# RWKV-7 recurrence on eight cores: rows and values loaded apart, the carried factor moved, new ticks

## The chip, the cores and the metric

One Trainium2 chip, 8 cores. Each core runs the same program; it gets the window of tokens that ends with its own 256 and computes those 256 rows of the output. The time is the device time of the slowest core, in microseconds (us). Engines: PE (TensorE), DVE (VectorE), ACT (ScalarE), POOL (GpSimd), SP (SyncE, whose queue issues the DMAs).

## The reference

One layer (DEPTH = 1) on 2048 tokens of 1024 numbers: RMS norm, RWKV-7 time mixing with 16 heads of 64, then a gated feed-forward part with a causal convolution. The part that matters here is the recurrence of each head with its 64x64 state:

```
def rwkv7_step(state, inp):
    r, w, k, v, a, b = inp
    sa = jnp.einsum('bhij,bhj->bhi', state, a)
    state = state * w[:, :, None, :] + sa[..., None] * b[:, :, None, :] + v[..., None] * k[:, :, None, :]
    y = jnp.einsum('bhij,bhj->bhi', state, r)
    return state, y
```

Its y goes through a norm per head (mean, variance, eps 64e-5), gets a bonus term and a gate, and then the output projection.

## The kernel before

Three stages precede the recurrence: projections of keys and values for all tokens of the window, which leave per chunk of 128 tokens a block of "rows" (a, b, k, decays) and of "values" in DRAM, and the projections of the own tokens, which leave `own_rows` (r, gate, bonus). `finish_tokens` follows it.

`recur` (line 1388) walks 16 chunks (`NI`). A chunk is solved by a triangular inverse. The 8 pairs of heads are split in two groups g = 0, 1 of 4 pairs (8 heads). For each chunk i and group g the steps are, with the engine that takes each PE result out of PSUM:

- inverse chain (bank `INV`): `b` attends a with b (PE), DVE writes it under a mask into `att_b` (L1785), POOL multiplies `att_b` into `tT16` (L1567, `begin_inverse`), ACT copies it to `m16` (L1679), POOL makes the rest `m_lo` (L1573); `t` transposes (PE, ACT); then for m = 2, 4, ..., 64 `u{m}` (PE, ACT), `w{m}` and `wT{m}` (PE, DVE for most, ACT for w32 and wT64).
- solve chain (bank `SOL`): `k` (PE, DVE into `att_k`), `tok` (PE, ACT), `rhs_k` (PE, with the values), `rhs` (PE with the carried state `z`, ACT), `z0`, `r0`, `d0`, `r1` (PE, ACT), `d1` (PE, DVE; POOL adds `x_sum` for it after `d0`), `zn` (PE; DVE adds the old state).
- After `zn` of chunk i-1, `next_state(i)` on DVE makes the factor `fac` (L1746: end decay of rows i-1 times start decay of rows i) and the carried state `zc` (L1751). POOL spreads it into `z` (L1586) at tick `tok` of chunk i, and PE reads it in `rhs`.
- In the last three chunks (13 to 15, `FIRST` = 13) the output is made too: `rb`, `rk` (PE, DVE into `att_rb`, `att_rk`), `Y` (PE, ACT), `centred` and `var` (PE, ACT), two reciprocals on DVE, gating on POOL.

Order: every engine runs its own instruction stream in order. All streams are written by one loop, `all_steps`, which counts ticks. A chunk's inverse has 64 ticks (`PERIOD`), group 1 runs 32 ticks behind group 0 (`OFFSETS`). `inverse_at`, `solve_at` and, for chunks with output, `solve_full_at` say at which tick of the period a step is written. The solve of chunk i-1 is written in period i; the names of `GATHER` in that table belong to chunk i itself. Ticks are no times: they only fix the order, and semaphores do the waiting. In each chain a step is issued on PE when the fill before the last one has been taken (`wait_before`) and when its inputs are there (`wait_taken`).

Loads: rows and values are double-buffered (`i % 2`). SP's `load(i, g)` (L1641, L1643) waits until chunk i-2 is done with the buffer (`zn`, or `Y` with output) and until `fac` of chunk i-1 is made, and both DMAs count on one semaphore, so `wait_rows` waits for both. Before chunk 2's loads, SP waits for the own rows to be stored and loads them in three DMAs of 1536 KB into `owns` (L1656).

Of the kernel before, what the change touches and what calls it, by code (L numbers as in the profile page):

```python
# [9 lines left out]
u32 = mybir.dt.uint32  # L10
f32r = mybir.dt.float32r
ALU = mybir.AluOpType
# [36 lines left out]
CREDIT = 64  # L49
# [9 lines left out]
SA, SB, SK, SM, SE = 0, 128, 256, 384, 385  # L59
# [1308 lines left out]
class RecurSignals:  # L1368
    NG = 2
# [18 lines left out]
def recur(nc, k, a, late, masks, rows_first, vals_first, signals, own_stored, scratch, v_dram, own_rows, gated, later):  # L1388
# [6 lines left out]
    NG = 2  # L1395
# [5 lines left out]
    NI = NCH  # L1401
# [33 lines left out]
    with ExitStack() as c:  # L1435
# [25 lines left out]
            signals.sum_ready, signals.fac_ready, signals.zc_ready, signals.z_ready)  # L1461
        yn_ready, ya_ready, gated_ready, yg_ready = (
            signals.yn_ready, signals.ya_ready, signals.gated_ready, signals.yg_ready)
        owns_loaded = [sem(f"owns_loaded{n}") for n in range(OC)]
        cleared = sem("cleared"); cleared_u = sem("cleared_u"); cleared_state = sem("cleared_state"); cleared_late = sem("cleared_late")

        def wait_taken(eng, g, i, name):

            if (i, name) in nth_took:
                eng.wait_ge(took[taker[i, name]][chain_of[name]][g], CREDIT + nth_took[i, name])  # L1470
# [10 lines left out]

        def wait_rows(eng, g, i):

            eng.wait_ge(rows_loaded[i % 2][g], CREDIT + 32 * (i // 2 + 1))

        def wait_owns(eng, i):
            eng.wait_ge(owns_loaded[i - FIRST], 16)
# [8 lines left out]
        def wait_late(eng, g):  # L1496
# [1 line left out]

        inverse_at = {"b": 0, "m16": 8, "t": 13, "u2": 14, "w2": 16, "wT2": 19, "u4": 21, "w4": 24, "wT4": 33,
                "u8": 35, "w8": 41, "wT8": 43, "u16": 44, "w16": 46, "wT16": 47, "u32": 48, "w32": 50, "wT32":
                52, "u64": 55, "wT64": 62}
        solve_at = {"z0": 0, "r0": 7, "d0": 11, "r1": 14, "d1": 17, "zn": 23, "k": 30, "tok": 40, "rhs_k": 45,
                "rhs": 48}
        solve_full_at = {"z0": 0, "r0": 5, "d0": 7, "r1": 12, "d1": 13, "zn": 14, "rb": 16, "rk": 21, "Y": 31,
                "centred": 36, "var": 38, "k": 43, "recip0": 44, "tok": 45, "rhs_k": 49, "recip1": 54, "rhs":
                55}
        PERIOD = 64
        GATHER = ("k", "tok", "rhs_k", "rhs")  # L1510
        OFFSETS = (0, 32)
        at_tick = lambda table: [[name for name, t in table.items() if t == tick] for tick in range(PERIOD)]
        inverse_steps, solve_short, solve_full = at_tick(inverse_at), at_tick(solve_at), at_tick(solve_full_at)

        def all_steps(do):

            for n in range(PERIOD * (NI + 1) + OFFSETS[-1]):
                for g in range(NG):
                    i, at = divmod(n - OFFSETS[g], PERIOD)
                    if 0 <= i < NI:  # L1520
                        for name in inverse_steps[at]:
                            do(name, i, g)
                for g in range(NG):
                    i, at = divmod(n - OFFSETS[g], PERIOD)
                    if 0 <= i <= NI:
                        for name in (solve_full if full(i - 1) else solve_short)[at]:
                            of = i if name in GATHER else i - 1
                            if 0 <= of < NI:
                                do(name, of, g)

        of_pair = lambda g: slice(g * GP, (g + 1) * GP)
        by_head = lambda b: b.rearrange("p (h t) -> p h t", t=HD)
# [21 lines left out]
        with nc.Block() as block:  # L1554
# [78 lines left out]

            @block.sync
            def _(sp):
                def load(i, g):

                    u = i % 2
                    wait_filled(sp, g, i - 2, "Y" if full(i - 2) else "zn")
                    sp.wait_ge(fac_ready[g], CREDIT + max(0, i - 1))  # L1640
                    sp.dma_start(rows[u][:, of_pair(g), :], scratch[i, of_pair(g), :, :].rearrange("p q r -> q p r"))\  # L1641
                      .then_inc(rows_loaded[u][g], 16)
                    sp.dma_start(vals[u][:, of_pair(g), :].rearrange("t p d -> t (p d)"), v_dram[i, :, g * GP * P:(g + 1) * GP * P])\  # L1643
                      .then_inc(rows_loaded[u][g], 16)

                def reuse(i):
                    for g in range(NG):
                        sp.wait_ge(yg_ready[g], CREDIT + 2 * (i - FIRST + 1))
                    if i - FIRST in late.WO_SLOTS:
                        late.load_wo(nc, sp, a, i - FIRST)  # L1650

                for i in range(NI):
                    if i == 2:
                        sp.wait_ge(own_stored, 16)
                        for n in range(OC):
                            sp.dma_start(owns[n], own_rows[n, :, :, :].rearrange("p q r -> q p r"))\  # L1656
                              .then_inc(owns_loaded[n], 16)
                    for g in range(NG):
                        if i > 0:
                            load(i, g)  # L1660
                    if i == FIRST - 1:
                        late.load_wo(nc, sp, a, SLOTS - 1)
                    if i - 2 >= FIRST:
                        reuse(i - 2)
                for i in range(max(FIRST, NI - 2), NI):
                    reuse(i)
# [57 lines left out]
            def _(dve):  # L1724
# [4 lines left out]
                def grow(g, m, table, mask, b, part):  # L1729
# [7 lines left out]
                        last = V.tensor_scalar(table[down, :, across], got, 1.0, None, ALU.mult)  # L1737
                    last.then_inc(took["dve"][INV][g], 1)

                def next_state(i, g):  # L1740


                    wait_rows(dve, g, i)
                    if i == 1:
                        dve.wait_ge(cleared_state, 2 * NG)
                    V.tensor_tensor(fac[g][:, :, :], rows[(i - 1) % 2][:, of_pair(g), SE:SE + 1], rows[i % 2][:, of_pair(g), SM:SM + 1],  # L1746
                                    ALU.mult).then_inc(fac_ready[g], 1)
                    wait_taken(dve, g, i - 1, "zn")
                    dve.wait_ge(fac_ready[g], CREDIT + i)
                    dve.wait_ge(z_ready[g], CREDIT + i - 1)  # L1750
                    V.tensor_tensor(zc[g][:, :, :], zt[g][:, :, :], fac[g][:, :, :].to_broadcast([P, GP, HD]), ALU.mult)\  # L1751
                     .then_inc(zc_ready[g], 1)
# [12 lines left out]
                def do(name, i, g):  # L1765
# [10 lines left out]
                    if name in ("b", "k", "rb", "rk"):  # L1776
# [10 lines left out]
                         .then_inc(took["dve"][chain_of[name]][g], 1)  # L1787
                        if (name, i, g) == ("b", 0, 0):
                            set_up_rest()
                    elif name[0] == "w":  # L1790
                        m = int(name.lstrip("wT"))
                        l = LEVELS.index(m)
# [26 lines left out]
            def _(pe):  # L1819
# [19 lines left out]
                def do(name, i, g):  # L1839
                    if name == "rhs_k":  # L1840
                        if i == 0:
                            wait_set_up(pe)
                        wait_taken(pe, g, i, "tok")
                        b = by_head(banks[g][SOL][:, 0, :])
                        for h in range(GH):
                            T.matmul(b[:, h, :], att_k[g][:, h, :],
                                     vals[i % 2][:, g * GP + h // 2, (h % 2) * HD:(h % 2 + 1) * HD],
                                     start=(h == 0), stop=False, skip_group_check=True)
                        return
# [651 lines left out]
```

## Time and profile before

| | us |
|---|---|
| median of 3 runs (lowest, highest) | 1520.34 (1517.79, 1523.21) |
| profiled execution, its own time | 1517.06 |
| its span on the slowest core (7) | 1515.3 |
| spans of the eight cores | 1495.6 to 1515.3 |
| PE busy, share of the span | 88% |
| DVE, ACT, POOL busy | 64%, 52%, 36% |
| mean granted TensorE clock, cores | 0.958 to 0.970 |

The time is the device's; the span runs from the first to the last instruction of one core. A timeline row tells the start, the duration and, in brackets, how long the engine was idle ahead of it and what released it. A group of matmuls on one row is shown as long as its first start to its last end; as matmuls are pipelined, the next group can start before that end. The recurrence begins at about 690 us, and its last instructions end at about 1256 us.

### The profile page before, as it was taken

The numbers are of one execution on the slowest core, as the hardware profiler recorded it, in microseconds if no ns is written. First come the engines' busy times: TensorE is split into PE (matmuls) and PEld (weight loads), VectorE is DVE, ScalarE is ACT, GpSimd is POOL, SyncE is SP. The second block draws the span as 40 slices with busy tenths as digits, with TensorE's granted clock in tenths as the row PEclk, the third lists the DMA queues.
The fourth block names the chain that finished last, engine by engine and source line by source line (L and its number), as shares of the span: only waits on it lengthen the run. The fifth ranks groups of instructions, "written<-read, shape, count | busy, mean of one in ns | idle before, by whom it ended". The sixth has DMA issues, their size and how long they took to land. (4 is left out here: it accounts for less than half of the span.)

```text
span 1515.3 us, 36597 instructions; the slowest of 8 cores (1495.6 to 1515.3 us)
## 1 busy us (share of the span) xinstructions
PE 1336.9 (88%) x15026; PEld 1185.9 (78%) x15026; DVE 971.4 (64%) x1510; ACT 795.2 (52%) x1439; POOL 551.5 (36%) x484
## 2 busy tenths in 40 slices
PE   1698998989988999896999999999989877799997
PEld 0688887878876788785888888888878755799886
DVE  3238876886789724155676766667656625677776
ACT  3446676666664321333666666666654524444443
POOL 2013323331464421643535344453533420233442
PEclk9799999999999999997999999999999977899999
DMA  4524542454467753277122212123211107256650
GB/s 113 111 57 109 119 101 87 114 124 86 134 156 196 189 165 106 77 234 253 58 75 70 86 58 86 59 85 115 71 58 31 42 29 191 88 177 185 181 167 28
DMA packets 152051, 169.52 MB, mean 112 GB/s; under 512 B 8830, under 2 KB 134990, under 8 KB 151886
## 3 DMA queue, kind: packets, MB, share of 16 engines
q1 hardware_dynamic: 151886, 167.18, 39.0%
q8 instruction: 121, 1.98, 0.5%
q14 instruction: 44, 0.36, 0.1%
HBM read 115.11 MB, written 52.04 MB: 110 GB/s over the span
## 5 line engine op out<-in xcount | busy, mean ns | idle before, releaser
L1567 POOL TENSOR_TENSOR tT<-att_b,masks_memory 128x1024 f16<-128x1024 f32 x32 | 76.2, 2381 | 251.0 <-DVE att_b L1785 251.0
L1731 DVE CAST_PREDICATED t<-masks_memory,bank_inv 128x512 f16<-128x512 uint32 x128 | 90.7, 709 | 114.5 <-PE bank_inv L1913 114.4
L1672 ACT ACTIVATE u<-bank_inv 128x512 f16<-128x512 f32 x192 | 114.7, 598 | 60.8 <-PE bank_inv L1894 50.2
L571 POOL TENSOR_TENSOR arena<-arena 128x256 f32<-128x256 f32 x64 | 52.0, 813 | 236.6 <-ACT arena L712 196.2
L2113 POOL TENSOR_TENSOR w_split<-w_raw,w_split 128x1024 fp32r<-128x1024 f32 x22 | 77.6, 3526 | 165.6 <-ACT w_split L2221 165.6
L1067 PE MATMUL pK<-mix_even,weights 128*128 128x256 f32 x768 | 117.9, 306 | 11.2 <-issue 11.2
L1067 PE MATMUL pK<-mix_odd,weights 128*128 128x256 f32 x768 | 118.8, 307 | 0.9 <-POOL mix_odd L580 0.9
L1067 PEld LDWEIGHTS pK<-mix_even,weights 128*128 128x128 f32 x768 | 105.3, 199 | 15.0 <-issue 11.6
L1067 PEld LDWEIGHTS pK<-mix_odd,weights 128*128 128x128 f32 x768 | 105.2, 198 | 5.0 <-POOL mix_odd L580 1.1
L1731 DVE CAST_PREDICATED tT<-masks_memory,bank_inv 128x512 f16<-128x512 uint32 x128 | 90.6, 708 | 8.2 <-PE bank_inv L1913 8.1
L865 DVE SCALAR_TENSOR_TENSOR mix_raw<-mix_raw,vec,y_both 128x256 f32<-128x256 f32 x128 | 80.1, 690 | 0.6
L1894 PE MATMUL bank_inv<-t,m 128*128 128x64 f16 x1280 | 65.0, 193 | 12.1 <-DVE t L1731 10.1
L2167 PEld LDWEIGHTS bank_f<-y_split,w_split 128*128 128x128 f32 x528 | 67.2, 195 | 9.3 <-DVE w_split L2302 6.8
L580 POOL TENSOR_TENSOR mix_odd<-mix_raw,mix_odd 128x1024 fp32r<-128x1024 f32 x16 | 42.5, 2659 | 84.7 <-ACT mix_odd L653 84.7
L2167 PE MATMUL bank_f<-y_split,w_split 128*128 128x258 f32 x528 | 70.3, 291 | 3.1 <-DVE y_split L2354 1.4
L1672 ACT ACTIVATE res<-bank_sol 128x512 bf16<-128x512 f32 x96 | 57.3, 596 | 25.3 <-PE bank_sol L1918 16.7
L670 ACT ACTIVATE keys_t<-pK 128x256 f32<-128x256 f32 x64 | 24.5, 383 | 85.0 <-PE pK L1067 84.8
L1573 POOL TENSOR_TENSOR m_lo<-att_b,m 128x1024 f16<-128x1024 f32 x32 | 68.2, 2130 | 0.0
L2302 DVE TENSOR_TENSOR w_split<-w_raw,w_split 128x2048 fp32r<-128x2048 f32 x22 | 50.4, 2292 | 27.6 <-ACT w_split L2217 27.6
L859 DVE TENSOR_TENSOR mix_raw<-y_both 128x2048 f32<-128x2048 f32 x16 | 36.6, 2287 | 48.8 <-POOL mix_even L580 27.9
L2173 PE MATMUL bank_f<-y_split,w_split 128*128 128x256 f32 x528 | 67.1, 283 | 0.0
L2184 PE MATMUL bank_f<-w_split,mix_odd 128*128 128x512 f32 x264 | 64.8, 394 | 2.5 <-DVE mix_odd L2383 2.5
(310 smaller groups left out, 3821.6 us busy)
## 6 DMA issues: line engine op xcount, KB each, us to landing
scratch_rows<-arena SPq DMA_DIRECT2D x64, 386.0 KB, 3.9
w_raw<-in_ffn_w_in_dram SPq DMA_DIRECT2D x44, 512.0 KB, 5.4
first_rows<-scratch_rows SPq DMA_DIRECT2D x16, 772.0 KB, 4.5
rows<-scratch_rows SPq DMA_DIRECT2D x16, 772.0 KB, 4.5
w_raw<-in_ffn_w_out_dram SPq DMA_DIRECT2D x22, 512.0 KB, 6.5
xb<-in_x_dram SPq DMA_DIRECT2D x8, 1024.0 KB, 11.4
y_normed<-y_both SPq DMA_DIRECT2D x8, 1024.0 KB, 12.3
y_both<-y_normed SPq DMA_DIRECT2D x7, 1028.0 KB, 9.3
```

Source lines behind the costliest of these rows:

```text
L571: G.tensor_tensor(out_rows[i][:, :, SA:SA + C], kk[i][:, :].rearrange("q (c t) -> q c t", t=C), ex[i][:, PRE, :, 0:C], ALU.mult).then_inc( ...
L865: last = V.scalar_tensor_tensor(out=raw[:, q, :], in0=raw[:, q, :], scalar=k.vec[:, mu + q:mu + q + 1], in1=yT[tile_of(tt)][:, q, 1:T + 1] ...
L1067: mm = T_.matmul(pK[p % 2][:, 0:T], wk[:, x, p, q, :], mix[tt % 2][:, y, q, :], start=(q == 0 and j == 0), stop=(q == KC - 1 and j == 2))
L1567: G.tensor_tensor(tT16[g][i % 2][:, :, :], att_b[g][:, :, :], start[:, :].unsqueeze(1).to_broadcast([P, GH, C]), ALU.mult).then_inc(tT_rea ...
L1573: G.tensor_tensor(m_lo[g][i % 2][:, :, :], att_b[g][:, :, :], m16[g][i % 2][:, :, :], ALU.subtract)\
L1672: nc.scalar.activation(out, in_, ACT.Copy, scale=scale).then_inc(took["act"][chain_of[name]][g], 1)
L1731: V.copy_predicated(halves_of_heads(table, m, part), halves(mask.bitcast(u32), m, part).unsqueeze(1).to_broadcast([P, GH, HC // m, m]), b. ...
L1894: mm = T.matmul(out[:, h, :], m16[g][i % 2][:, h, :], halves(t16[g][:, h, :], m, 0), start=True, stop=True)
L2113: nc.gpsimd.tensor_tensor(split(f % 2, LO, OUT), raw[slot(f)][:, OUT, :], split(f % 2, HI, OUT).bitcast(f32), ALU.subtract).then_inc(w_lo_ ...
L2167: mm = T_.matmul(pg[s][:, 0:TG], split(s, x, GATE)[:, q * P:(q + 1) * P], y2[:, y, q, WN - TG:WN], start=(q == 0 and j == 0), stop=(q == K ...
L2173: mm = T_.matmul(pu[s][:, 0:T], split(s, x, UP)[:, q * P:(q + 1) * P], y2[:, y, q, WN - T:WN], start=(q == 0 and j == 0), stop=(q == KC - ...
L2184: mm = T_.matmul(po[b][half][:, :], act2[s][:, x, b * P:(b + 1) * P], split(s, y, OUT)[:, half * 512:(half + 1) * 512], start=(f == 0 and ...
```

## The change

- `load` is split into `load_rows` and `load_vals`. The rows of chunk i wait for `rhs` of chunk i-2 (`rk` with output), the values still for `zn` (or `Y`). The values get semaphores of their own (`vals_loaded`, not for chunk 0), awaited in `rhs_k`. In SP's queue come rows of both groups, then values of both groups, and only then, at i = 2, the own rows.
- The factor `fac` leaves `next_state` (after `zn`) and is made by `carry_factor` on DVE, right after `b` of the same chunk has been written into `att_b`.
- The tables hold other ticks, and ticks of the solve may be 64 or more: `all_steps` looks back one more period. `z0` goes from tick 0 to 19 of the next period, `zn` from 23 to 47, `k` from 30 to 56, `rhs` from 48 to 76; the inverse's `m16` and `t` come earlier, and `wT4` before the other group's `b`.

The computation is the same.

```diff
@@ -1461,6 +1461,7 @@
             signals.sum_ready, signals.fac_ready, signals.zc_ready, signals.z_ready)
         yn_ready, ya_ready, gated_ready, yg_ready = (
             signals.yn_ready, signals.ya_ready, signals.gated_ready, signals.yg_ready)
+        vals_loaded = [[sem(f"vals_loaded{u}_{g}") for g in range(NG)] for u in range(2)]
         owns_loaded = [sem(f"owns_loaded{n}") for n in range(OC)]
         cleared = sem("cleared"); cleared_u = sem("cleared_u"); cleared_state = sem("cleared_state"); cleared_late = sem("cleared_late")
@@ -1481,7 +1482,14 @@
         def wait_rows(eng, g, i):
-            eng.wait_ge(rows_loaded[i % 2][g], CREDIT + 32 * (i // 2 + 1))
+            eng.wait_ge(rows_loaded[i % 2][g], CREDIT + 16 * (i // 2 + 1) + (16 if i % 2 == 0 else 0))
+
+        def wait_vals(eng, g, i):
+
+            if i == 0:
+                wait_rows(eng, g, 0)
+            else:
+                eng.wait_ge(vals_loaded[i % 2][g], 16 * ((i + 1) // 2))
         def wait_owns(eng, i):
             eng.wait_ge(owns_loaded[i - FIRST], 16)
@@ -1498,35 +1506,36 @@
-        inverse_at = {"b": 0, "m16": 8, "t": 13, "u2": 14, "w2": 16, "wT2": 19, "u4": 21, "w4": 24, "wT4": 33,
-                "u8": 35, "w8": 41, "wT8": 43, "u16": 44, "w16": 46, "wT16": 47, "u32": 48, "w32": 50, "wT32":
-                52, "u64": 55, "wT64": 62}
-        solve_at = {"z0": 0, "r0": 7, "d0": 11, "r1": 14, "d1": 17, "zn": 23, "k": 30, "tok": 40, "rhs_k": 45,
-                "rhs": 48}
-        solve_full_at = {"z0": 0, "r0": 5, "d0": 7, "r1": 12, "d1": 13, "zn": 14, "rb": 16, "rk": 21, "Y": 31,
-                "centred": 36, "var": 38, "k": 43, "recip0": 44, "tok": 45, "rhs_k": 49, "recip1": 54, "rhs":
-                55}
+        inverse_at = {"b": 0, "m16": 2, "t": 8, "u2": 15, "w2": 22, "wT2": 23, "u4": 25, "w4": 29, "wT4": 30, "u8": 33,
+                "w8": 35, "wT8": 36, "u16": 39, "w16": 42, "wT16": 45, "u32": 46, "w32": 52, "wT32": 53, "u64": 56,
+                "wT64": 59}
+        solve_at = {"z0": 19, "r0": 23, "d0": 28, "r1": 37, "d1": 42, "zn": 47, "k": 56, "tok": 65, "rhs_k": 71, "rhs":
+                76}
+        solve_full_at = {"z0": 19, "r0": 23, "d0": 27, "r1": 32, "d1": 34, "zn": 37, "rb": 44, "rk": 48, "Y": 56, "centred":
+                60, "var": 65, "k": 68, "tok": 73, "rhs_k": 77, "recip0": 78, "rhs": 79, "recip1": 81}
         PERIOD = 64
         GATHER = ("k", "tok", "rhs_k", "rhs")
         OFFSETS = (0, 32)
-        at_tick = lambda table: [[name for name, t in table.items() if t == tick] for tick in range(PERIOD)]
+        at_tick = lambda table: [[name for name, t in table.items() if t == tick] for tick in range(2 * PERIOD)]
         inverse_steps, solve_short, solve_full = at_tick(inverse_at), at_tick(solve_at), at_tick(solve_full_at)
         def all_steps(do):
-            for n in range(PERIOD * (NI + 1) + OFFSETS[-1]):
+            for n in range(PERIOD * (NI + 2) + OFFSETS[-1]):
                 for g in range(NG):
-                    i, at = divmod(n - OFFSETS[g], PERIOD)
-                    if 0 <= i < NI:
-                        for name in inverse_steps[at]:
-                            do(name, i, g)
+                    of, at = divmod(n - OFFSETS[g], PERIOD)
+                    for i, tick in ((of - 1, at + PERIOD), (of, at)):
+                        if 0 <= i < NI:
+                            for name in inverse_steps[tick]:
+                                do(name, i, g)
                 for g in range(NG):
-                    i, at = divmod(n - OFFSETS[g], PERIOD)
-                    if 0 <= i <= NI:
-                        for name in (solve_full if full(i - 1) else solve_short)[at]:
-                            of = i if name in GATHER else i - 1
-                            if 0 <= of < NI:
-                                do(name, of, g)
+                    of, at = divmod(n - OFFSETS[g], PERIOD)
+                    for period, tick in ((of - 1, at + PERIOD), (of, at)):
+                        if 0 <= period <= NI:
+                            for name in (solve_full if full(period - 1) else solve_short)[tick]:
+                                i = period if name in GATHER else period - 1
+                                if 0 <= i < NI:
+                                    do(name, i, g)
         of_pair = lambda g: slice(g * GP, (g + 1) * GP)
         by_head = lambda b: b.rearrange("p (h t) -> p h t", t=HD)
@@ -1633,15 +1642,20 @@
             @block.sync
             def _(sp):
-                def load(i, g):
+                def load_rows(i, g):
                     u = i % 2
-                    wait_filled(sp, g, i - 2, "Y" if full(i - 2) else "zn")
+                    wait_filled(sp, g, i - 2, "rk" if full(i - 2) else "rhs")
                     sp.wait_ge(fac_ready[g], CREDIT + max(0, i - 1))
                     sp.dma_start(rows[u][:, of_pair(g), :], scratch[i, of_pair(g), :, :].rearrange("p q r -> q p r"))\
                       .then_inc(rows_loaded[u][g], 16)
+
+                def load_vals(i, g):
+
+                    u = i % 2
+                    wait_filled(sp, g, i - 2, "Y" if full(i - 2) else "zn")
                     sp.dma_start(vals[u][:, of_pair(g), :].rearrange("t p d -> t (p d)"), v_dram[i, :, g * GP * P:(g + 1) * GP * P])\
-                      .then_inc(rows_loaded[u][g], 16)
+                      .then_inc(vals_loaded[u][g], 16)
                 def reuse(i):
                     for g in range(NG):
@@ -1650,14 +1664,16 @@
                         late.load_wo(nc, sp, a, i - FIRST)
                 for i in range(NI):
+                    if i > 0:
+                        for g in range(NG):
+                            load_rows(i, g)
+                        for g in range(NG):
+                            load_vals(i, g)
                     if i == 2:
                         sp.wait_ge(own_stored, 16)
                         for n in range(OC):
                             sp.dma_start(owns[n], own_rows[n, :, :, :].rearrange("p q r -> q p r"))\
                               .then_inc(owns_loaded[n], 16)
-                    for g in range(NG):
-                        if i > 0:
-                            load(i, g)
                     if i == FIRST - 1:
                         late.load_wo(nc, sp, a, SLOTS - 1)
                     if i - 2 >= FIRST:
@@ -1737,14 +1753,18 @@
                         last = V.tensor_scalar(table[down, :, across], got, 1.0, None, ALU.mult)
                     last.then_inc(took["dve"][INV][g], 1)
+                def carry_factor(i, g):
+
+                    wait_rows(dve, g, i)
+                    dve.wait_ge(zc_ready[g], CREDIT + i - 1)
+                    V.tensor_tensor(fac[g][:, :, :], rows[(i - 1) % 2][:, of_pair(g), SE:SE + 1], rows[i % 2][:, of_pair(g), SM:SM + 1],
+                                    ALU.mult).then_inc(fac_ready[g], 1)
+
                 def next_state(i, g):
-                    wait_rows(dve, g, i)
                     if i == 1:
                         dve.wait_ge(cleared_state, 2 * NG)
-                    V.tensor_tensor(fac[g][:, :, :], rows[(i - 1) % 2][:, of_pair(g), SE:SE + 1], rows[i % 2][:, of_pair(g), SM:SM + 1],
-                                    ALU.mult).then_inc(fac_ready[g], 1)
                     wait_taken(dve, g, i - 1, "zn")
                     dve.wait_ge(fac_ready[g], CREDIT + i)
                     dve.wait_ge(z_ready[g], CREDIT + i - 1)
@@ -1787,6 +1807,8 @@
                          .then_inc(took["dve"][chain_of[name]][g], 1)
                         if (name, i, g) == ("b", 0, 0):
                             set_up_rest()
+                        if name == "b" and i > 0:
+                            carry_factor(i, g)
                     elif name[0] == "w":
                         m = int(name.lstrip("wT"))
                         l = LEVELS.index(m)
@@ -1841,6 +1863,7 @@
                         if i == 0:
                             wait_set_up(pe)
                         wait_taken(pe, g, i, "tok")
+                        wait_vals(pe, g, i)
                         b = by_head(banks[g][SOL][:, 0, :])
                         for h in range(GH):
                             T.matmul(b[:, h, :], att_k[g][:, h, :],
```

## Rows read from the trace of the kernel before

**Rows 1.** The page's first line.

```profile
span 1515.3 us, 36597 instructions; the slowest of 8 cores (1495.6 to 1515.3 us)
```

**Rows 2.** Stages: us, busy (count) of PE, PEld, DVE, ACT, POOL; PEclk, DMA, GB/s.

```profile
820.00:880.00 60.00, 56.89 (x1229) 53.34 (x1224) 41.44 (x68) 40.15 (x66) 26.37 (x16) 1.00 0.23 73
1180.00:1240.00 60.00, 49.68 (x736) 40.81 (x738) 33.36 (x38) 21.84 (x38) 18.70 (x21) 0.91 0.06 19
```

**Rows 3.** Timeline of POOL: its product of att_b; start us, us, instruction, [idle before].

```profile
694.02 2.70 POOL L1567 TENSOR_TENSOR tT<-att_b,masks_memory 128x1024 f16<-128x1024 f32 x1 [1.14 <-DVE att_b L1785]
...
722.91 2.37 POOL L1567 TENSOR_TENSOR tT<-att_b,masks_memory 128x1024 f16<-128x1024 f32 x1 [7.85 <-DVE att_b L1785]
...
884.03 2.38 POOL L1567 TENSOR_TENSOR tT<-att_b,masks_memory 128x1024 f16<-128x1024 f32 x1 [8.04 <-DVE att_b L1785]
...
1105.96 2.37 POOL L1567 TENSOR_TENSOR tT<-att_b,masks_memory 128x1024 f16<-128x1024 f32 x1 [8.13 <-DVE att_b L1785]
...
1176.59 2.35 POOL L1567 TENSOR_TENSOR tT<-att_b,masks_memory 128x1024 f16<-128x1024 f32 x1 [3.95 <-DVE att_b L1785]
```

**Rows 4.** Timeline of PE, one half period: b, z0, u8, r0, ...

```profile
881.18 1.06 PE L1835 MATMUL bank_inv<-first_rows 64*128 64x128 f32 x16
882.17 0.41 PE L1826 MATMUL bank_sol<-res,tT 128*128 128x64 bf16 x8
...
882.66 0.39 PE L1894 MATMUL bank_inv<-t,m 128*128 128x64 f16 x8
883.27 0.20 PE L1931 MATMUL bank_sol<-x,m 128*128 128x64 bf16 x1 [0.22 <-ACT x L1672]
...
883.75 1.07 PE L1867 MATMUL bank_sol<-ident,first_rows 128*128 128x128 f32 x8
884.72 0.39 PE L1913 MATMUL bank_inv<-u,tT 128*128 128x64 f16 x8
...
885.90 0.41 PE L1894 MATMUL bank_inv<-t,m 128*128 128x64 f16 x8 [0.32 <-DVE t L1731]
886.56 0.61 PE L1881 MATMUL bank_inv<-masks_memory,tT 128*128 128x128 f16 x8 [0.25 <-POOL tT L1567]
887.00 1.95 PE L1846 MATMUL bank_sol<-first_rows,att_k 128*128 128x64 f32 x16
888.79 0.40 PE L1913 MATMUL bank_inv<-u,tT 128*128 128x64 f16 x8
...
895.82 1.06 PE L1835 MATMUL bank_inv<-rows 64*128 64x128 f32 x16
```

**Rows 5.** Timelines of ACT and DVE around the same b.

```profile
882.62 0.60 ACT L1672 ACTIVATE x<-bank_sol 128x512 bf16<-128x512 f32 x1 [1.73 <-PE bank_sol L1826]
...
882.64 1.31 DVE L1785 COPY_PREDICATED att_b<-masks_memory,bank_inv 128x1024 f32<-128x1024 uint32 x1
883.86 0.71 DVE L1731 CAST_PREDICATED tT<-masks_memory,bank_inv 128x512 f16<-128x512 uint32 x1
```

**Rows 6.** Timelines of POOL and DVE where z and the factor met.

```profile
1137.94 1.06 POOL L1586 TENSOR_TENSOR z<-zc,ones_head 128x512 f32<-128x512 f32 x1
...
1138.45 0.58 DVE L1746 TENSOR_TENSOR fac<-rows,first_rows 128x4 f32<-128x4 f32 x1
1139.12 0.42 DVE L1751 TENSOR_TENSOR zc<-zt,fac 128x256 f32<-128x256 f32 x1
```

**Rows 7.** SP's queue at the start; DMA issues there: count, KB each, us to landing.

```profile
693.44 11.51 SPq L1656 DMA_DIRECT2D w_raw<-own_rows  x3
...
w_raw<-own_rows SPq DMA_DIRECT2D x3, 1536.0 KB, 17.4
```

**Rows 8.** Timeline of PE at the end: last wT64, z0, d1.

```profile
1215.74 0.43 PE L1908 MATMUL bank_inv<-tT,u 64*64 64x64 f16 x8
...
1220.13 0.41 PE L1826 MATMUL bank_sol<-res,tT 128*128 128x64 bf16 x8
...
1227.09 0.41 PE L1826 MATMUL bank_sol<-res,tT 128*128 128x64 bf16 x8 [0.69 <-ACT res L1672]
```

## The prediction

> **What bounds the kernel now.** I read the page first, then the stages, then PE instruction by instruction. The page gives a span of 1515.3 us [rows 1]; the profiled execution took 1517.1, and the median of the runs shown is 1520.3, 3.2 above it. The recurrence runs from about 690 to 1256 us. In a stretch of it PE is busy 56.9 of 60 us, at a granted clock of 1.00, while VectorE has 41 and ScalarE 40 [rows 2]. Only in the last 60 us, where the chains run out of company, does PE fall to 49.7 and the clock to 0.91 [rows 2]. So PE sets the pace, in a written order in which it never overtakes. The two groups of heads alternate: I call 32 ticks a half period. In it every step of a chunk is done once, by one group or the other. It lasts 14.64 us in the steady part (PE's `b` at 881.18 and 895.82) [rows 4], and 26 of them lie between 722.91 and 1105.96, 14.73 on average [rows 3].
>
> Busy is not the same as issuing. A group of eight 64-column matmuls shows 0.40 us, but the next starts 0.245 later (two groups from 882.17 to 882.66) [rows 4]. A wait of 0.22 in the idle column is thus a hole of 0.22 + 0.16 in the issue. The waits of one half period are `r0` on ScalarE (0.22), `u16` on VectorE (0.32) and `t` on POOL (0.25) [rows 4], so holes of 0.38, 0.48 and 0.41, and some 0.25 beside them that no wait shows (`u64` and the like, an estimate). That is 1.5 us, and leaves 13.1 us of pure issue. The change doesn't alter that work, so 1.5 us per half period is all that new ticks can give in the steady part: 26 x 1.5 = 39 us.
>
> **The round trips,** from rows. `z0` at 882.17, taken by ScalarE at 882.62 for 0.60, `r0` at 883.27: 1.10 us from PE through ScalarE to PE [rows 4, 5]. Through VectorE it is 0.43 + 0.69 + 0.06 = 1.18 (882.17's lag to the taker, a cast of 0.69 to 0.71) [rows 4, 5]. `b` to `t` goes 1.16 on PE, 1.31 on VectorE, 0.08 to POOL (884.03), 2.38 there, 0.15 back [rows 3 to 5]: at least 5.15, and 5.38 now, as VectorE has the other group's `att_k` in front. The rule is that PE stands still where less issue than this lies between a step and the one that needs it.
>
> **The new ticks, folded into one half period** (X begins a chunk, Y is half a period in): `b`X, `u8`Y, `tok`X, `w8`Y, `wT8`Y, `r1`Y, `u16`Y, `rhs_k`X, `t`X, `w16`Y, `d1`Y, `rhs`X, `wT16`Y, `u32`Y, `u2`X, `zn`Y, `z0`X, `w32`Y, `wT32`Y, `w2`X, `wT2`X, `r0`X, `u64`Y, `k`Y, `u4`X, `wT64`Y, `d0`X, `w4`X, `wT4`X. Issue lengths: `b` and `k` 0.99, `r` 0.48, `tok` 0.97, `t` 0.44, `rhs_k` 1.79, small ones 0.245 [rows 4]; `rhs` about 1.0, `zn` about 1.1, `u64` and `wT64` about 0.36 (estimates from the same timeline).
> - `z0` to `r0`: `w32`, `wT32`, `w2`, `wT2` and itself, 1.16, against 1.10. The hole of 0.38 goes.
> - `b` to `t`: 3.14 to `u16`, then 0.27 (below), 0.24 and `rhs_k` 1.79, together 5.44 against 5.15. The hole of 0.41 goes.
> - `w8` to `u16`: VectorE gets `b` at 1.19, is free of it 1.22 later (att_b 882.64, next 883.86) [rows 5], does the moved factor (0.24 of its queue), then `w8`: `u16` can start at 3.41 and PE is there at 3.14. Hole 0.27, instead of 0.48.
> - `u4` to `w4`: `u4`, `wT64`, `d0`, 0.84 against 1.10. A new hole of 0.26.
> - `rhs` needs POOL's `z`: POOL does att_b's product until 4.99, `z` until 6.04; PE comes at 6.35. It fits by 0.2, and only because `z` stands ahead of `m_lo` there.
> - `wT64` to the next `b`, `u8` to `w8`, `u32` to `w32` and `zn` to `k` all have 0.02 to 1.4 to spare.
>
> 13.1 + 0.27 + 0.26 = 13.6 us, 1.0 less than now. 26 x 1.0 = **26 us**, bounds 10 (half of the holes come back through queues I placed wrongly) and 35.
>
> **The moved factor.** It cost the chain `zn` to `zc` about 0.24 (VectorE's queue), and now lies behind `b`'s attend, where the 0.24 is in the sum above. More hangs on whom it meets. In the full chunks `fac` started at 1138.45 while POOL's `z` ran from 1137.94, took 0.58 in place of some 0.16, and the next product began at 1139.12, just after POOL's end at 1139.00 [rows 6]. A VectorE product of two SBUF operands waited there for POOL. In its new place it starts about 1.22 after att_b's start, and POOL's 2.38 us product about 1.39 after it (884.03 against 882.64) [rows 3, 5]. The factor is ahead by 0.15 to 0.17, its own length, so it should pass first, at a cost of nothing to 0.1; if POOL were first, VectorE would stand for 2.4 us in every half period (rival B).
> The Trainium skill, "SBUF — State Buffer", section "SBUF: two separate sides", says that VectorE with two SBUF inputs and a GpSimd operation that reads SBUF take the shared ports as an exclusive lock for a whole instruction, whoever starts first. By that rule, the trace agrees: 0.58 and an end at POOL's end.
>
> **Loads.** `zn` moves from tick 23 to 47, so values now start 17 ticks ahead of `b`; rows go by `rhs` at tick 76 of two chunks before, 52 ticks or some 22 us ahead, and behind the other group's values never less than 49. They land in a few us, so nothing is late. One load is: the three own-row loads leave the start (693.44, 11.5 us to issue, 17.4 to landing) [rows 7] and now stand behind `vals` of chunk 2, which wait for `zn` of chunk 0 in group 1, tick 143, about 752 us. Chunk 3's rows queue behind them: issued near 764, landed at 770 to 773, and `b` of chunk 3 wants them at about 771. Cost **1 us**, bounds 0 and 6, once.
>
> **The start.** The first chunk's inverse is bound by its round trips: 694.02 to 722.91, 28.9 us for two half periods with little PE work [rows 3]. `wT4` and `u8` no longer stand behind group 1's start, but `t` of group 1 comes ahead of `w16`. I count about **3 us** gained, bounds 0 and 4.
>
> **The end.** A full half period adds `rb` and `rk` (1.0 each, as `b`), `Y` (4.0: `wT64` 1215.74 to 1220.13 less 0.36) [rows 8], `centred` and `var` (about 1 each): 21.1 of issue. Walked as above, `centred` behind `Y` and `tok` behind `k` leave 0.4: 21.5. Now from `b` of chunk 14 (1105.96 less 2.9) to the last `d1` at 1227.09 it is 124 us [rows 3, 8]. New: 13.6 (the solve of chunk 13 has moved out of it), 19.6 (no `var`, no `k`), 21.5, 21.5, then 18.9 to the last `wT64` (no chunk begins any more), then the drain. There `d0` to `rk` of group 0 and `k` to `r1` of group 1 are still to do, with `Y`: the round trips `d1` to `zn`, `k` to `tok`, `Y` to `centred`, `centred` to `var` stand open, 22.7 us where 11.35 are now. Sum 117.8. **6 us** gained, bounds -3 and 10. After the last `d1` nothing changes.
>
> **Sum.** 26 + 3 + 6 - 1 = 34 us. 1517.1 - 34 = 1483; against the median 1520.3 - 34 = **1486**.
>
> **Rivals.**
> A. The steady half period shrinks by only 0.5, since a queue of ScalarE or VectorE (`m_lo`, `att_k` before `w4`) delays one more step; then 13 + 3 + 4 - 1 = 19, 1501. For it: five edges have less than 0.3 to spare. Against it: the same arithmetic gives the present holes to 0.05.
> B. Slower: POOL gets the ports ahead of the factor. VectorE is free at 5.0 in place of 2.65, `u16` comes at 5.9 in place of 3.41, the half period is 16.1, 1.4 longer than now: 26 x 1.4 = 36, less 3 from the start, 1 for the loads added; the end breaks even: 1554. It decides where the factor starts later than 0.17 after the place I give it, for instance because its waits are read only when att_b is done. For it: the 0.58 [rows 6]. Against it: VectorE's next instruction starts before att_b's end (883.86 against 883.95) [rows 5].
> C. Slightly slower: something the change doesn't touch sets the half period. Then only the longer drain (+11.3, of which 5 come back in the halves before) and the loads are left: about +4, 1524. Against it: each hole has a named releaser.
> D. The ticks do nothing and the drain is made up for: 1520.
>
> **Chances.** Forecast 0.70, A 0.16, B 0.07, C 0.04, D 0.03. The likeliest has its own range from 1474 to 1497 (its terms' bounds, not all at once). With A and what lies beyond it to the slow side the range is 1470 to 1513. 0.3% or 4.6 us is what can be told from no change here: faster 0.86, same 0.04, slower 0.10.
>
> **What would show it.** Right: POOL's products of att_b 13.5 to 13.8 apart, no wait of `r0` on ScalarE nor of `t` on POOL, a wait of `u16` on VectorE near 0.1 and of `w4` on ScalarE near 0.1, `fac` at 0.16 and POOL starting 0.08 to 0.15 after att_b; own rows issued near 752; over 20 us from the last `wT64` to the last `d1`. Wrong: `fac` of 2 us or more, half periods over 14.2, a wait for `rows` on PE in every chunk, or a granted clock under 1.00 in the steady part.

## The result, and the profile after

| | before | changed |
|---|---|---|
| median, us | 1519.65 | 1502.65 |
| profiled execution, us | 1517.06 | 1498.88 |
| span of the slowest core, us | 1515.3 | 1497.1 |
| ratio, 95% interval | | 0.9878 [0.9854, 0.9901] |

The changed kernel is faster by 1.2%, some 18.5 us; the ratio leaves out an execution in which one half of the chip ran at a lower granted clock (1535.91 us), the median of 1502.65 counts it. The sign was right and 1502.65 is inside the range (1470 to 1513), but the likeliest time, 1486, missed by 17 us; the result lies on rival A's figure (1501), for another reason than A gave.

The page after, first line and PE's share (rows 1 answer to it):

```profile
span 1497.1 us, 36659 instructions; the slowest of 8 cores (1485.5 to 1497.1 us)
...
PE 1346.8 (90%) x15026; PEld 1200.1 (80%) x15026; DVE 970.7 (65%) x1510; ACT 798.0 (53%) x1439; POOL 557.8 (37%) x484
```

The stages after (columns as in [rows 2]), and the 4 us behind the worst stall:

```profile
774.00:778.00 4.00, 3.43 (x29) 3.21 (x30) 1.30 (x2) 0.60 (x1) 0.00 (x0) 0.50 0.16 58
...
820.00:880.00 60.00, 59.57 (x1256) 55.91 (x1253) 44.45 (x70) 41.76 (x67) 29.05 (x18) 1.00 0.23 74
```

In the steady part PE is now shown busy for 59.6 of 60 us, against 56.9 [rows 2], and no row of this stretch names a wait of PE any more. Read by that column alone, PE would be full and the gain 4.7% of 380 us, 18 us. The pace says less. POOL's products of `att_b`, one in each half period (as [rows 3]):

```profile
716.92 2.36 POOL L1576 TENSOR_TENSOR tT<-att_b,masks_memory 128x1024 f16<-128x1024 f32 x1 [9.73 <-DVE att_b L1805]
...
758.38 2.36 POOL L1576 TENSOR_TENSOR tT<-att_b,masks_memory 128x1024 f16<-128x1024 f32 x1 [1.08 <-DVE att_b L1805]
...
778.12 2.37 POOL L1576 TENSOR_TENSOR tT<-att_b,masks_memory 128x1024 f16<-128x1024 f32 x1 [4.19 <-DVE att_b L1805]
...
793.88 2.37 POOL L1576 TENSOR_TENSOR tT<-att_b,masks_memory 128x1024 f16<-128x1024 f32 x1 [1.08 <-DVE att_b L1805]
...
1090.16 2.37 POOL L1576 TENSOR_TENSOR tT<-att_b,masks_memory 128x1024 f16<-128x1024 f32 x1 [1.09 <-DVE att_b L1805]
```

Steady, they come 14.11 us apart (793.88 to 1090.16 is 21 of them), not 13.6 as forecast, against 14.64. Two half periods stand out: 19.74 us (758.38 to 778.12) and 15.76 behind it. Medians over the cores, before and after: the first two half periods 28.9 and 27.8 us, the 26 that follow 383.4 and 370.9, the last three 70.6 and 58.0, the drain up to the finishing stage 80.5 and 90.3. The whole recurrence, from the first of these products to the finishing stage, takes 564.0 and 546.0. What lies behind it takes 256.7 before and 258.4 after, and 256.3 and 257.1 in two more executions of the changed kernel; the change doesn't touch it.

PE after, one half period, with the points of [rows 4] (`b`, `u8`; `wT8`, `u16`; `u4`, `wT64`, `d0`, `w4`, `wT4`, the next `b`):

```profile
875.89 1.16 PE L1857 MATMUL bank_inv<-first_rows 64*128 64x128 f32 x16
...
876.98 0.41 PE L1917 MATMUL bank_inv<-t,m 128*128 128x64 f16 x8
...
877.22 1.07 PE L1890 MATMUL bank_sol<-ident,rows 128*128 128x128 f32 x8
...
878.36 0.40 PE L1936 MATMUL bank_inv<-tT,u 128*128 128x64 f16 x8
...
879.31 0.41 PE L1917 MATMUL bank_inv<-t,m 128*128 128x64 f16 x8
...
888.31 0.41 PE L1917 MATMUL bank_inv<-t,m 128*128 128x64 f16 x8
...
888.65 0.44 PE L1931 MATMUL bank_inv<-tT,u 64*64 64x64 f16 x8
...
889.02 0.41 PE L1848 MATMUL bank_sol<-res,tT 128*128 128x64 bf16 x8
...
889.41 0.41 PE L1936 MATMUL bank_inv<-u,tT 128*128 128x64 f16 x8
...
889.66 0.40 PE L1936 MATMUL bank_inv<-tT,u 128*128 128x64 f16 x8
...
889.99 1.16 PE L1857 MATMUL bank_inv<-rows 64*128 64x128 f32 x16
```

The two holes that the walk named are there. `r1` starts 0.24 after `wT8` (878.60) and takes 0.48, so PE is free at 879.07, and `u16` starts at 879.31: 0.24. `d0` at 889.02 leaves PE free at 889.26, and `w4` starts at 889.41, which is `u4` (888.31) plus the round trip of 1.10: 0.15. No idle time stands in a bracket: 0.16 of each hole vanishes behind the matmuls' tails, and the 0.08 that is left of the larger one isn't shown. The holes sum to 0.39 of 14.10, the issue to 13.71. Before, they were 0.38, 0.48 and 0.41, and the issue 13.37. The step into `u64` is no hole, though the prediction counted it as one. It took 0.34 then, and `u4` to `wT64`, where nothing is waited for, takes 0.34 now (888.31 to 888.65):

```profile
892.33 0.40 PE L1894 MATMUL bank_inv<-t,m 128*128 128x64 f16 x8
892.67 0.44 PE L1891 MATMUL bank_inv<-t,m 64*64 64x64 f16 x8
```

So the same matmuls take 0.34 us longer to issue in the new order, and I had put the old issue at 13.1, not 13.37.

VectorE and POOL after, around the same `b`:

```profile
877.10 1.35 DVE L1805 COPY_PREDICATED att_b<-masks_memory,bank_inv 128x1024 f32<-128x1024 uint32 x1
...
878.33 0.16 DVE L1760 TENSOR_TENSOR fac<-rows,first_rows 128x4 f32<-128x4 f32 x1
...
878.56 0.69 DVE L1747 CAST_PREDICATED t<-masks_memory,bank_inv 128x512 f16<-128x512 uint32 x1
...
878.53 2.37 POOL L1576 TENSOR_TENSOR tT<-att_b,masks_memory 128x1024 f16<-128x1024 f32 x1 [1.08 <-DVE att_b L1805]
```

The factor starts 1.23 after att_b, takes 0.16, and POOL follows 0.08 after att_b's end (878.45). Rival B didn't come.

Chunk 3's rows: SP's queue, and PE's row for `b`:

```profile
751.37 5.64 SPq L1675 DMA_DIRECT2D w_raw<-own_rows  x3
...
757.11 8.13 SPq L1650 DMA_DIRECT2D rows<-scratch_rows  x2
...
760.33 0.20 PE L1954 MATMUL bank_sol<-x,m 128*128 128x64 bf16 x1 [1.66 <-issue]
...
767.37 0.22 PE L1966 MATMUL bank_sol<-vals,tok 128*64 128x64 f32 x1 [0.74 <-issue]
...
774.57 2.08 PE L1857 MATMUL bank_inv<-rows 64*128 64x128 f32 x16 [2.12 <-DMA rows<-scratch_rows]
```

The own rows start at 751.37, and chunk 3's rows are issued from 757.11 on behind them (forecast near 764). While the three loads run, PE stands twice with `issue` as the cause, 1.66 and 0.74 us (that its instructions come late through the same DMA engines would fit, and is only argued). Then it waits 2.12 for the rows, until 774.57, by then at the lower of its two clocks, 1.2 GHz (the attend takes 2.08 in place of 1.16, and the stage row shows 0.50).

The end after (last `wT64` and `d1`, as [rows 8]):

```profile
1186.26 0.43 PE L1931 MATMUL bank_inv<-tT,u 64*64 64x64 f16 x8
...
1209.96 0.40 PE L1848 MATMUL bank_sol<-res,tT 128*128 128x64 bf16 x8
```

From the last `wT64` to the last `d1` it is 23.7 us, where 11.35 were and 22.7 were forecast.

### The profile page after: what moved, and what is told of

The parts are those of the page before. It is cut to its first block and busy times, and to the rows that moved or that the text cites. A ratio compares the mean times of both kernels' runs of the same rounds, so it can differ in the third digit from the quotient of the medians.

```text
span 1497.1 us, 36659 instructions; the slowest of 8 cores (1485.5 to 1497.1 us)
## 1 busy us (share of the span) xinstructions
PE 1346.8 (90%) x15026; PEld 1200.1 (80%) x15026; DVE 970.7 (65%) x1510; ACT 798.0 (53%) x1439; POOL 557.8 (37%) x484
## 5 line engine op out<-in xcount | busy, mean ns | idle before, releaser
L1688 ACT ACTIVATE u<-bank_inv 128x512 f16<-128x512 f32 (+1 forms) x192 | 111.3, 598 | 78.7 <-PE bank_inv L1917 76.5
L1588 POOL TENSOR_TENSOR x_sum<-x 128x512 f32<-128x512 bf16 x32 | 37.0, 1156 | 198.1 <-ACT x L1688 198.1
L1688 ACT ACTIVATE res<-bank_sol 128x512 bf16<-128x512 f32 x96 | 57.3, 596 | 32.6 <-PE bank_sol L1954 16.6
L2190 PEld LDWEIGHTS bank_f<-y_split,w_split 128*128 128x128 f32 x528 | 70.8, 204 | 3.5 <-DVE y_split L2377 1.8
L2196 PE MATMUL bank_f<-y_split,w_split 128*128 128x256 f32 x528 | 70.7, 294 | 0.0
L2196 PEld LDWEIGHTS bank_f<-y_split,w_split 128*128 128x128 f32 x528 | 68.8, 206 | 0.0
```

The costliest lines, as they stand in the source:

```text
L1688: nc.scalar.activation(out, in_, ACT.Copy, scale=scale).then_inc(took["act"][chain_of[name]][g], 1)
L2190: mm = T_.matmul(pg[s][:, 0:TG], split(s, x, GATE)[:, q * P:(q + 1) * P], y2[:, y, q, WN - TG:WN], start=(q == 0 and j == 0), stop=(q == K ...
L2196: mm = T_.matmul(pu[s][:, 0:T], split(s, x, UP)[:, q * P:(q + 1) * P], y2[:, y, q, WN - T:WN], start=(q == 0 and j == 0), stop=(q == KC - ...
```

## The experiments

All ratios compare with the kernel before; the changed kernel is the base of each edit. My theory at this point: the gain is the ticks'; the half period fell short by issue time that the order costs; the own rows cost more than counted; and factor and loads bring nothing by themselves. Rivals: the earlier rows or the shorter chain to the carried state bring the gain; or the factor in VectorE's queue makes the hole that is left.

**The changed kernel again, twice** (labels after_again and after_third).

> The changed kernel once more, as the base of the others. 0.9878 of the kernel before again (1501 to 1503 us against 1520), steady half period 14.11 us, and one half period of 16 to 20 us in which chunk 3's rows come late. If that long half period was a mishap of one execution, it is gone here.

> The changed kernel again, as the partner of the next run on the same chip: 0.987 to 0.989 of the kernel before, a long half period of 15 to 20 us where chunk 3 begins, on every core.

Measured: 0.9865 [0.9832, 0.9897] and 0.9878 [0.9829, 0.9927]; the median half period is 14.10 to 14.12 us on all 16 cores, and the one in which chunk 3 begins took 15.3 to 19.9. It is a stall of the program, not of one execution.

**Own rows early** (own_early and own_early_again).

```diff
 for i in range(NI):
+    if i == 2:
+        sp.wait_ge(own_stored, 16)
+        ... (the three loads into owns)
     if i > 0:
         ... (load_rows, load_vals)
-    if i == 2:
-        ...
```

> The three own-row loads go back ahead of chunk 2's rows, as in the kernel before; all else is the changed kernel. If they are what makes chunk 3's rows late, the long half period (19.7 and 15.8 against 14.1 on the slowest core) shrinks to 14.1 to 14.6, and 4 to 7 us go: about 1496. If the rows are late for another reason (SP's order of rows and values, HBM shared by the cores), the long half period stays and so does the time.

> The changed kernel with the own-row loads back ahead of chunk 2's rows, as a version of its own: 26 half periods in 366 us (no long one) in place of 368 to 373, so 3 to 6 us under its partner, 0.984 to 0.986 of the kernel before. If the other half periods give the gain back, both are alike.

Measured: 0.9847 [0.982, 0.9875] (1498.5 us) and 0.9834 [0.9781, 0.9888] (1496.55 us). The intervals overlap with those of the changed kernel beside them (0.9865 and 0.9878). The 26 half periods don't: they take 366.0 to 366.3 us on 13 of 16 cores and at most 368.0 on the others, where the changed kernel takes 368.2 to 373.2. The whole recurrence takes 540 to 544 where it takes 541 to 549. The same half periods and the own rows' issue, in own_early:

```profile
694.77 10.65 SPq L1670 DMA_DIRECT2D w_raw<-own_rows  x3
...
764.60 2.36 POOL L1576 TENSOR_TENSOR tT<-att_b,masks_memory 128x1024 f16<-128x1024 f32 x1 [1.09 <-DVE att_b L1805]
...
778.73 2.36 POOL L1576 TENSOR_TENSOR tT<-att_b,masks_memory 128x1024 f16<-128x1024 f32 x1 [1.11 <-DVE att_b L1805]
```

The half period of chunk 3 is 14.13, as its neighbours are within 0.02. The own rows' place made the rows late. This version is faster than the kernel before by 1.5 to 1.7%. Against the changed kernel its ratios don't decide; by the medians of the recurrence (542 against 546) it is some 4 us ahead.

**Factor back behind zn** (fac_late).

```diff
 # at b
-    carry_factor(i, g)
 # next_state(i, g)
+    carry_factor(i, g)
```

> The carried factor goes back to its place after zn (VectorE), the new ticks and the split loads stay. My theory of the holes: the factor stands between b and w8 in VectorE's queue, and u16 waits 0.24 us for it in each half period; without it u16's hole is gone, the half period 13.87, 26 x 0.24 = 6 us less. Rows then wait for the factor of the chunk before, made 17 ticks (7.5 us) ahead of b, against 4.6 us to land: just in time. Rival: the rows come too late, b waits for a DMA in every half period, and the time is up by 10 us or more; that would be what the move was needed for. Third: the factor was never in the way, same time.

Measured: 1.005 [1.0022, 1.0079], slower than the kernel before. The rival came. SP issues the rows only when the factor of the chunk before is made, and PE waits for the DMA in most half periods:

```profile
875.02 1.36 DVE L1806 COPY_PREDICATED att_b<-masks_memory,bank_inv 128x1024 f32<-128x1024 uint32 x1 [0.18 <-PE bank_inv L1856]
...
876.49 0.69 DVE L1747 CAST_PREDICATED t<-masks_memory,bank_inv 128x512 f16<-128x512 uint32 x1
...
883.74 0.37 SPq L1650 DMA_DIRECT2D first_rows<-scratch_rows  x1
...
890.06 2.08 PE L1856 MATMUL bank_inv<-first_rows 64*128 64x128 f32 x16 [2.07 <-DMA first_rows<-scratch_rows]
```

They are issued at 883.74 and awaited from about 888 to 890.06; half periods average 14.8 to 15.2 us. And `w8`'s cast comes 1.47 after att_b (875.02, 876.49), as with the factor between them (877.10, 878.56: 1.46): the factor had cost nothing. The hole before `u16` is `w8`'s own round trip, 878.13 plus 1.18.

**Old ticks, new loads and factor** (old_ticks).

```diff
-        inverse_at, solve_at, solve_full_at of the changed kernel
+        inverse_at, solve_at, solve_full_at of the kernel before
```

> The split loads and the moved factor with the ticks of the kernel before. If the ticks bring the gain, it is gone: half period 14.64, plus up to 0.24 for the factor ahead of w8, so 1520 to 1526. If the earlier rows or the shorter chain from zn to the carried state brought it, it stays near 1502.

Measured: 0.9992 [0.9973, 1.0011], half period 14.64 us. The loads and the factor alone bring nothing, and here too the factor costs nothing.

**Rows when the values start** (rows_after_zn).

```diff
 def load_rows(i, g):
-    wait_filled(sp, g, i - 2, "rk" if full(i - 2) else "rhs")
+    wait_filled(sp, g, i - 2, "Y" if full(i - 2) else "zn")
```

> The changed kernel, but SP starts the rows when it starts the values, after zn (Y with output) of two chunks before; factor and ticks as changed. With the new ticks zn stands only 17 ticks (7.5 us) ahead of b. If the earlier rows are what the new ticks live on, b waits for a DMA in most half periods, the mean half period is 14.7 to 15.0, and the time is 1520 to 1530, as where the factor was put back. If 7.5 us are enough (rows land in 4.6 us alone), it stays near 1502, and the lateness seen with the factor put back had another cause.

Measured: 0.9978 [0.9947, 1.0009]. The time (1518.73) is just under the 1520 to 1530 of the first case, the place is not as expected. In the short chunks the median half period is 14.12 to 14.20: the rows have 4.75 us here and mostly make it.

```profile
865.01 14.48 SPq L1650 DMA_DIRECT2D first_rows<-scratch_rows  x2
...
869.76 1.16 PE L1857 MATMUL bank_inv<-first_rows 64*128 64x128 f32 x16
...
1137.79 1.16 PE L1857 MATMUL bank_inv<-rows 64*128 64x128 f32 x16 [2.23 <-DMA rows<-scratch_rows]
```

The loss is in single late half periods (375.5 to 380.1 us for 26, against about 371), and in the output chunks, where `Y` stands only 8 ticks ahead of `b`: the last three half periods take 63 to 65 us in place of 58.0, with a DMA wait of 2.23 us at 1137.79. So the earlier rows, the moved factor and the ticks are all needed: with any one of them taken back, no gain is left that stands clear of the interval.

**The factor behind w8** (fac_behind_w8).

```diff
 # at b
-    carry_factor(i, g)
+    due.append((i, g))
 # after the cast of w8 (the other group's)
+    carry_factor(*due.pop(0))
```

> The factor on VectorE one step later, behind w8 of the other group, so that it starts about 0.7 us into POOL's product of att_b. If VectorE's two-operand SBUF product waits for POOL to finish, fac takes 1.5 to 1.8 us in place of 0.16 and ends with POOL's product; wT8's cast is pushed back by as much, but w16 needs it only 3.9 us after w8, so the time stays within 3 us of the changed kernel. If they don't exclude each other, fac takes 0.16. For the hole before u16: if the factor in the queue made it, it closes (half period 13.87, 6 us less); if it is w8's own round trip of 1.18 us, it stays 0.24.

Measured: 0.9892 [0.985, 0.9934], 14.11 us. DVE and POOL:

```profile
881.82 1.35 DVE L1805 COPY_PREDICATED att_b<-masks_memory,bank_inv 128x1024 f32<-128x1024 uint32 x1
...
883.29 0.69 DVE L1747 CAST_PREDICATED t<-masks_memory,bank_inv 128x512 f16<-128x512 uint32 x1
...
883.89 1.75 DVE L1760 TENSOR_TENSOR fac<-rows,first_rows 128x4 f32<-128x4 f32 x1
...
885.57 0.68 DVE L1747 CAST_PREDICATED tT<-masks_memory,bank_inv 128x512 f16<-128x512 uint32 x1
...
883.25 2.38 POOL L1576 TENSOR_TENSOR tT<-att_b,masks_memory 128x1024 f16<-128x1024 f32 x1 [1.08 <-DVE att_b L1805]
```

`fac` takes 1.75 us, ends at 885.64, POOL's product at 885.63. The two exclude each other, and the changed kernel escapes it by 0.2 us. `wT8` is late by 1.7 us and nobody minds; the hole before `u16` stays.

**Rival B by hand** (fac_after_pool).

```diff
 def carry_factor(i, g):
     wait_rows(dve, g, i)
+    dve.wait_ge(tT_ready[g], CREDIT + i + 1)
```

> Rival B made by hand: the factor, between att_b and w8, waits until POOL's product of att_b is done. My sum for B: VectorE stands 2.4 us, u16 comes 2.3 to 2.5 us later, half period 16.1 to 16.6, time 1550 to 1565. If it is less, later holes would have swallowed part of it.

Measured: 1674.28 us, one run; a half period of 20.5, not 16.1 to 16.6. POOL, DVE, PE and the stage:

```profile
886.29 1.05 POOL L1595 TENSOR_TENSOR z<-zc,ones_head 128x512 f32<-128x512 f32 x1
...
886.42 0.95 DVE L1761 TENSOR_TENSOR fac<-first_rows,rows 128x4 f32<-128x4 f32 x1 [2.52 <-POOL tT L1576]
...
888.02 0.61 PE L1918 MATMUL bank_inv<-t,m 128*128 128x64 f16 x8 [3.35 <-DVE t L1747]
...
888.44 3.65 PE L1870 MATMUL bank_sol<-first_rows,att_k 128*128 128x64 f32 x16
...
891.89 1.06 PE L1905 MATMUL bank_inv<-masks_memory,tT 128*128 128x128 f16 x8
...
940.00:1000.00 60.00, 49.94 (x851) 47.49 (x849) 31.91 (x46) 28.87 (x47) 19.81 (x12) 0.83 0.18 54
```

VectorE is free late and `u16` comes late, as expected, but by 3.3 us in place of 2.3 to 2.5. The factor waits for POOL twice: released by the product of att_b, it starts 0.13 behind the start of POOL's next product, `z` (886.29), and ends 0.03 after it, 0.95 in place of 0.16. The 3.35 us of idle time are then paid twice: after them PE goes on at the lower clock (0.50 granted from 888 to 892), `rhs_k` takes 3.45 from start to start in place of 1.82, and the granted clock of the stage is 0.83, in every half period. A wait of 3.35 us cost 6.4 (20.5 less 14.1).

**k beside b** (k_beside_b).

```diff
-        solve_at = {... "k": 56, "tok": 65, ...}
+        solve_at = {... "k": 63, "tok": 65, ...}
```

> Only k's tick goes from 56 to 63 in the short chunks, so that its attend stands right ahead of the other group's b, as in the kernel before. My theory of the 0.46 us of issue that each half period gained: PE pays about 0.1 us each time the shape of the array changes (k and b use 64 rows, their neighbours 128), and the new order changes it oftener. Then k and b take 0.99 each from start to start in place of 1.09, and the step into b falls from 0.33 to 0.24; the pure issue falls by 0.3, while new holes open ahead of tok (0.3) and t, so the half period is 13.9 to 14.3. Rival: the 1.09 comes from what runs beside it on the other engines, and stays.

Measured: 1.0013 [0.998, 1.0047], half period 14.83. PE:

```profile
885.19 0.41 PE L1917 MATMUL bank_inv<-t,m 128*128 128x64 f16 x8 [0.42 <-DVE t L1747]
...
886.58 0.40 PE L1936 MATMUL bank_inv<-tT,u 128*128 128x64 f16 x8
...
886.91 1.16 PE L1857 MATMUL bank_sol<-rows 64*128 64x128 f32 x16
...
887.90 1.06 PE L1857 MATMUL bank_inv<-first_rows 64*128 64x128 f32 x16
...
888.89 0.41 PE L1917 MATMUL bank_inv<-t,m 128*128 128x64 f16 x8
...
889.49 1.09 PE L1890 MATMUL bank_sol<-ident,rows 128*128 128x128 f32 x8 [0.19 <-DVE att_k L1805]
```

`k` and `b` take 0.99 each, start to start, in place of 1.09, and one step (0.33, `wT4` to `k`) leads into both. So the pure issue falls, by the 0.2 of the two attends (0.3 expected), and the rival (neighbours on other engines) is out for these 0.2. The new holes were underestimated: `k` had filled the time between `u64` and `u4`, where VectorE's cast of `w2` isn't done, and now PE waits 0.42 by the column there and 0.19 for att_k before `tok`.

That it is the shape of the array and not the number type shows in the changed kernel's own rows: `u4` to `wT64` (both f16, 128x128 to 64x64) takes 0.34, while `u8` (f16) to `tok` (f32, both 128x128) took 0.24 (876.98 to 877.22). There are six changes of shape in the old half period (`w4`/`wT64`/`k`, `b`/`z0`, `u4`/`u64`/`zn`/`w4`) and nine in the new one. The 0.34 us of longer issue are then 0.11 for each of the three; 0.2 of it is shown by this run, the rest (`wT4` into `b`, `u2` into `zn`, `r0` into `u64`) is read from the steps and argued. The Trainium skill, "TensorEngine Tiling (Array Packing)", section "Tiling Modes", says that a change of tiling mode, other than one of the tile alone, drains the engine; by that rule, the traces agree: the steps into and out of the 64-row groups are the long ones.

## Why the prediction was right or wrong

- **What bounds the kernel**: right. PE's written order, and the holes in it, set the half period; loads and factor alone changed nothing (old_ticks 0.9992).
- **The round trips, and which holes go**: right in the main. `r0`'s and `t`'s holes are gone, those of `u16` and `w4` are there, at 0.24 and 0.15 (0.27 and 0.26 forecast). For `u16` the cause was wrong: I put it on the factor in VectorE's queue, and it is `w8`'s round trip; the two sums happened to agree, which was luck. The five terms listed for `b` to `t` add up to 5.08, not 5.15; nothing hangs on it, since `rhs_k` covers it either way.
- **"leaves 13.1 us of pure issue. The change doesn't alter that work"**: this is the step that failed. The work is the same, its issue isn't: 13.37 before, 13.71 after. The term 26 x 1.0 was 26 x 0.53 = 13.8. Of the 12 us that are missing, 7.0 are the old issue put too low by 0.27 (I had booked 0.25 us of unseen gaps as holes, and none of them was one), and 8.8 the issue that grew by 0.34 with the changes of shape; the smaller holes (0.39, not 0.53) gave 3.6 back.
- **Loads**: the place was right (own rows at 751.4, forecast 752; it is chunk 3's rows that come late), the price not: 1 us, bounds 0 and 6, against 2 to 7 us on the cores, since I counted only the rows' lateness (2.1 us here) and neither the `issue` waits while the DMA engines are full (a share of 1.02 from 757 to 768; 1.66 and 0.74) nor the lower clock behind the wait. Taking it away gave the recurrence some 4 us back.
- **The start**: 3 forecast, about 1 measured. Why is open.
- **The end**: 6 forecast, 3 measured. The longer drain was forecast at 22.7 and is 23.7; the last three half periods take 58.0 where 54.7 were forecast. In the first with `var`, a table load of 1.28 us on ScalarE stands in front of the square root, and `k` must wait for that result in the same bank (1.53 us at 1127.11); I had let `k` pass. What else the last half periods lose is open.
- **The moved factor**: right on its cost. It passes ahead of POOL by 0.2 us at no cost; behind `w8` it takes 1.75 us, to POOL's end. The Trainium skill, "SBUF — State Buffer", section "SBUF: two separate sides", calls this an exclusive lock held for a whole instruction; by that rule, the trace agrees. What I didn't see is what the move is for: without it the rows come too late.
- **Rivals**: A's time came, and its half period (0.53 shorter), not its mechanism (no further queue is late). B's price was far too low, 1554 against 1674: the wait was 3.3 us and not 2.4, and no term stood for the clock. C and D are out: the steady half period did shrink, and it does so only with the new ticks.

Sum in the recurrence: 1 + 12 + 3 = 16 us by its parts, 18 by the medians of the whole, and 18.5 [15, 22] by the ratio.

## What to carry to other kernels

In an order written by hand, holes can be forecast to a tenth of a microsecond from round trips read in the trace; the length of the issue between them must be taken from neighbours in the same order, as a step costs more where the array's shape changes. When transfers are reordered in a queue, add up the bytes in front of the one that is needed first. And when a change has three parts, look whether each is worth nothing without the others before judging one alone.

## What the runs showed of the hardware

- A change of array shape between matmuls cost some 0.1 us of issue: 0.33 or 0.34 from a group to the next in place of 0.24, and 1.09 in place of 0.99 for an attend that stands alone.
- An idle time of 3.35 us in PE's stream, once per half period, came with 0.50 granted behind it (888 to 892), took the granted clock of the stage to 0.83 and cost about twice its length (20.5 us per half period against 14.1).
- A VectorE product of two SBUF operands, 4 elements wide, took 1.75 us when it started 0.64 us into a POOL product of 2.38, 0.95 when it started 0.13 into one of 1.05, and 0.16 when it started 0.2 ahead of one.
